# VectorE's order in the front and at the output projection, six slots for modulation rows, and context parts sooner, in a two-layer diffusion backbone on eight cores

## The edit

VectorE's order: in the front, one or two more dot products stand ahead of each low part; at the output projection, pair 6's normalization goes ahead of pair 7's second maximum, and pair 7's goes one low part sooner. The jobs 16 to 45 use a ring of six slots (the two new ones lie where the context row, the lambdas and later the rotary table `trig` stand, so `trig` is loaded after job 46 instead of in the midst). 56 jobs instead of 50 precede the pairs; pair 0 has none between its key chunks (4 before), pairs 1 and 2 have one fewer each. ScalarE modulates the context segment after the copy of values step 9 instead of step 11. At the end of stage C, VectorE splits two parts of the next stage ahead instead of three.

```diff
--- before.py
+++ after.py
@@ -93,12 +93,13 @@
 
 
 JOBS = [("ctx", j) for j in range(FIRST)] + [("x", j) for j in range(FIRST, NADA)]
-JOBS_SEG = {2: (1, 1, 1), 3: (1, 1, 2), 4: (1, 1, 0)}
-JOBS_V = 50
-
-JOBS_STEP = [(0, 4, 4), (1, 2, 4), (1, 2, 4), (1, 2, 3), (1, 2, 3), (1, 2, 3), (1, 2, 3), (0, 0, 0)]
-
-RING_V, RING_P, RING_LAST = (0, 1, 2, 3), (0, 1, 3), (0, 1)
+JOBS_SEG = {2: (1, 1, 1), 3: (1, 1, 2), 4: (4, 1, 0)}
+JOBS_V = 56
+
+JOBS_STEP = [(0, 0, 4)] + [(1, 2, 3)] * 6 + [(0, 0, 0)]
+
+RING_V, RING_WIDE, RING_P, RING_LAST = (0, 1, 2, 3), (0, 1, 2, 3, 4, 5), (0, 1, 3), (0, 1)
+WIDE_FROM, WIDE_TO = FIRST, FIRST + 30
 RING_SWITCH = JOBS_V + sum(JOBS_STEP[0])
 RING_SWITCH_LAST = RING_SWITCH + sum(sum(n) for n in JOBS_STEP[1:6])
 
@@ -107,7 +108,8 @@
 
     places, last, fills = [], {}, {}
     for n in range(len(JOBS)):
-        ring, start = ((RING_V, 0) if n < RING_SWITCH else (RING_P, RING_SWITCH) if n < RING_SWITCH_LAST else
+        ring, start = ((RING_V, 0) if n < WIDE_FROM else (RING_WIDE, WIDE_FROM) if n < WIDE_TO else
+                       (RING_V, WIDE_TO) if n < RING_SWITCH else (RING_P, RING_SWITCH) if n < RING_SWITCH_LAST else
                        (RING_LAST, RING_SWITCH_LAST))
         place = ring[(n - start) % len(ring)]
         places.append((place, fills.get(place, 0), last.get(place)))
@@ -151,7 +153,7 @@
 PRAW_PLACE = praw_places()
 ROWS_BEHIND = 40
 
-AHEAD_HI, AHEAD_LO = {"O": 3, "F": 3, "C": 3}, {"O": 2, "F": 2, "C": 3}
+AHEAD_HI, AHEAD_LO = {"O": 3, "F": 3, "C": 3}, {"O": 2, "F": 2, "C": 2}
 
 
 def wait(eng, sem, value):
@@ -218,7 +220,7 @@
         cctx_row = at("c_ctx_row", [P, D], 168)
         lamv = at("lam_in", [P, 4, DH], 174)
         trig = at("trig", [P, 2, T], 168)
-        ada = [at(f"ada_ring{s}", [P, D], kb) for s, kb in enumerate((176, 180, 196, 200))]
+        ada = [at(f"ada_ring{s}", [P, D], kb) for s, kb in enumerate((176, 180, 196, 200, 168, 172))]
         raw = [at(f"w_raw{n}", [P, D], kb) for n, kb in enumerate((184, 188))]
         raw_sq = [at(f"w_raw_sq{n}", [P, D], kb) for n, kb in enumerate((160, 164))]
         raw_wv = [at(f"w_raw_wv{n}", [P, D], kb) for n, kb in enumerate((152, 156))]
@@ -282,7 +284,7 @@
         rows_in = [sem(f"rows_in{n}") for n in range(4)]
         ada0_in = [sem(f"ada0_in{s}") for s in range(FIRST // 2)]
         seg_in = [sem(f"seg_in{s}") for s in range(NSEG)]
-        ada_in = [sem(f"ada_in{s}") for s in range(4)]
+        ada_in = [sem(f"ada_in{s}") for s in range(len(RING_WIDE))]
         raw_in = [sem(f"raw_in{s}") for s in range(8)]
         praw_in = [sem(f"praw_in{s}") for s in range(max(PRAW_FIRST) + 1)]
 
@@ -467,6 +469,10 @@
                 place, _, before = JOB_PLACE[n]
                 if before is not None:
                     sp.wait_ge(job_done, FIRST + before + 1)
+                else:
+
+                    wait(sp, job_done, FIRST + FIRST if place == 4 else 0)
+                    wait(sp, lam_sum, 2 if place == 5 else 0)
                 sp.dma_start(ada[place][:], a["w_adaT"][JOBS[n][1]]).then_inc(ada_in[place], 16)
 
             sp.dma_start(c_line[:], a["c_lines"]).then_inc(c_in, 16)
@@ -487,14 +493,13 @@
             sp.dma_start(ident, a["ident"]).then_inc(ident_in, 16)
 
             sp.wait_ge(job_done, FIRST_ORDER.index(3) + 1)
-            for n in range(24):
+            for n in range(WIDE_TO + 4):
                 load_job(n)
 
-            sp.wait_ge(job_done, FIRST + FIRST)
-            sp.wait_ge(y_ready, NSEG)
+            sp.wait_ge(job_done, FIRST + WIDE_TO)
             sp.wait_ge(lam_sum, 2)
             sp.dma_start(trig[:], a["trig"]).then_inc(trig_in, 16)
-            for n in range(24, len(JOBS)):
+            for n in range(WIDE_TO + 4, len(JOBS)):
                 load_job(n)
 
             sp.wait_ge(job_done, FIRST + len(JOBS))
@@ -926,11 +931,11 @@
             load_raw(act, 10)
             load_raw(act, 11)
             split_hi(8)
-            for g in range(8, 12):
+            for g in range(8, 10):
                 v_copy(g)
             h_parts(NSEG - 1)
             load_raw(act, 12)
-            for g in range(12, 17):
+            for g in range(10, 17):
                 v_copy(g)
             split_hi(9)
             split_hi(10)
@@ -1197,12 +1202,13 @@
             normalize(1)
             first_dots(4, 8)
             pair_mods(1)
-            first_dots(8, 9)
+            first_dots(8, 10)
             h_low(0, 1, 2)
-            first_dots(9, 12)
+            first_dots(10, 12)
             pair_mods(2)
+            first_dots(12, 14)
             h_low(0, 2, 3)
-            first_dots(12, 16)
+            first_dots(14, 16)
             pair_mods(3)
             h_low(0, 3, 4)
 
@@ -1358,8 +1364,8 @@
 
             post_lo_upto(1)
             maximum(NPAIR - 1, 0)
+            out_norm(NPAIR - 2)
             maximum(NPAIR - 1, 1)
-            out_norm(NPAIR - 2)
             out_low(NPAIR - 2)
 
 
@@ -1451,9 +1457,9 @@
                     dve.wait_ge(gates_ready, len(ST))
                     gate_diag(s)
                     difference(NPAIR - 1)
+                    post_lo_upto(4)
+                    out_norm(NPAIR - 1)
                     post_lo_upto(5)
-                    out_norm(NPAIR - 1)
-                    post_lo_upto(6)
                     out_low(NPAIR - 1)
                     post_lo_upto(s["q_end"] + AHEAD_LO[s["kind"]])
                     gate_diag(ST[s["s"] + 1])
```

## The computation

```python
mod_x = (silu_c @ w_ada[i] + b_ada[i])[:, None, :]   # six rows: shift, scale, gate, twice
mod_c = silu_cc @ w_ada[i] + b_ada[i]
...
hx = modulate(rms_norm(x, g_mix_pre[i]), sh_m, sc_m)
if is_attn:    # layer 0: 8 head pairs, latent and context keys in one softmax
    hc = modulate(rms_norm(ctx, g_mix_pre[i]), csh_m, csc_m)
    yx, yc = diff_attention(hx, hc, j, i, ang_row, ang_col, ctx_live, ...)
else:          # layer 1: gated token MLP on chunks of 128
    yx = chunk_mlp(hx, j, w_uv, b_uv, g_sgu, b_sgu, w_spatial, b_spatial, w_cmlp_out)
x = x + g_m * rms_norm(yx, g_mix_post[i])
fx = swiglu(modulate(rms_norm(x, g_ffn_pre[i]), sh_f, sc_f), i, w_ffn_in, w_ffn_out)
x = x + g_f * rms_norm(fx, g_ffn_post[i])
```

## The kernel as it stood

| What | Value |
|---|---|
| time, median of 2 runs | 696.96 us (696.23 to 697.69) |
| the profiled execution's own time | 696.32 us |
| its span on the slowest core | 694.5 us |
| spans of the eight cores | 683.3 to 694.5 us |
| PE / PEld / DVE / ACT / POOL busy | 634.5 / 508.1 / 503.3 / 312.6 / 99.3 us |
| DMA | 170.13 MB, mean 245 GB/s |
| chain that ended last | PE 48%, issue 20%, DVE 14%, DMA 12% |
| `DMA ada_ring<-in_w_adaT` in that chain | 10% |

### Profiler output for the unedited kernel

How to read it: one execution, slowest core, us unless ns; L and a number is a source line. 1 busy time by engine, 2 the same in 40 slices (tenths; PEclk the granted TensorE clock), 3 DMA queues, 4 the chain that set the end, 5 groups by cost and what they waited for, 6 DMA issues and landing times.

```text
span 694.5 us, 7376 instructions; the slowest of 8 cores (683.3 to 694.5 us)
## 1 busy us (share of the span) xinstructions
PE 634.5 (91%) x2708; PEld 508.1 (73%) x2708; DVE 503.3 (72%) x694; ACT 312.6 (45%) x398; POOL 99.3 (14%) x62
## 2 busy tenths in 40 slices
PE   7489999999839999999998889999998986999996
PEld 4367778888737888889786667788876755678885
DVE  2785885546599888979775965777957595677782
ACT  4454731313202322332234765566647275556670
POOL 0250152006212132411301100000000100000000
PEclk9779988888877888889899988888888896888889
DMA  8995498499985754764356697999894689599940
GB/s 270 335 338 183 114 296 266 139 286 310 305 265 178 243 169 138 238 212 156 122 177 232 214 325 261 313 335 347 304 325 190 242 275 330 183 284 342 347 177 30
DMA packets 34582, 170.13 MB, mean 245 GB/s; under 512 B 3697, under 2 KB 4081, under 8 KB 23281
## 3 DMA queue, kind: packets, MB, share of 16 engines
q1 hardware_dynamic: 31122, 158.12, 68.8%
q10 hardware_dynamic: 3424, 11.54, 5.3%
HBM read 169.11 MB, written 0.52 MB: 244 GB/s over the span
## 4 chain that ended last, share of the span: by engine, by line
PE 48%; issue 20%; DVE 14%; DMA 12%; ACT 3%; POOL 3%; SPq 0%; DVEq 0%; POOLq 0%; ACTq 0%
DMA ada_ring<-in_w_adaT 10%; PE ps L550 8%; PE ps L552 8%; PE ps L551 8%; DVE ada_ring L1145 4%; PE ps L628 4%; PE ps L629 3%; PE ps L630 3%; PE ps L560 2%; PE ps L721 2%; DMA x_seg<-in_x_segs 2%; PE ps L644 2%; PE ps L608 2%; DVE post_split L1310 2%; POOL wv_split L1529 1%
## 5 line engine op out<-in xcount | busy, mean ns | idle before, releaser
L1310 DVE TENSOR_TENSOR post_split<-post_raw,post_split 128x2048 fp32r<-128x2048 f32 x76 | 171.3, 2288 | 40.5 <-ACT post_split L996 40.5
L996 ACT ACTIVATE post_split<-post_raw 128x2048 fp32r<-128x2048 f32 x76 | 142.4, 1908 | 14.2 <-PE ps L552 14.2
L550 PE MATMUL ps<-post_split,hT 128*128 128x512 f32 x184 | 81.8, 445 | 0.0
L551 PE MATMUL ps<-post_split,hT 128*128 128x512 f32 x184 | 79.1, 430 | 0.0
L550 PE MATMUL ps<-wv_split,h_all 128*128 128x512 f32 x160 | 69.6, 435 | 10.2 <-POOL h_all L1535 6.0
L552 PE MATMUL ps<-post_split,hT 128*128 128x512 f32 x184 | 78.9, 429 | 0.0
L628 PE MATMUL ps<-h_all,wqk_split 128*128 128x512 f32 (+1 forms) x192 | 74.9, 390 | 0.8 <-DVE small L1289 0.8
L630 PE MATMUL ps<-h_all,wqk_split 128*128 128x512 f32 (+1 forms) x192 | 73.3, 382 | 0.0
L629 PE MATMUL ps<-h_all,wqk_split 128*128 128x512 f32 (+1 forms) x192 | 73.3, 382 | 0.0
L551 PE MATMUL ps<-wv_split,h_all 128*128 128x512 f32 x160 | 67.9, 425 | 0.0
L552 PE MATMUL ps<-wv_split,h_all 128*128 128x512 f32 x160 | 67.9, 424 | 0.0
(11 more groups left out here) (152 smaller groups left out, 1065.1 us busy)
## 6 DMA issues: line engine op xcount, KB each, us to landing
post_raw<-in_w_post SPq DMA_DIRECT2D x82, 1024.0 KB, 12.5
ada_ring<-in_w_adaT SPq DMA_DIRECT2D x96, 512.0 KB, 5.8
ada_first<-in_w_adaT SPq DMA_DIRECT2D x8, 1024.0 KB, 21.1
w_raw<-in_w_qk ACTq DMA_DIRECT2D x16, 512.0 KB, 6.7
x_seg<-in_x_segs SPq DMA_DIRECT2D x5, 1024.0 KB, 18.8
w_raw<-in_w_v SPq DMA_DIRECT2D x4, 512.0 KB, 18.7
row<-in_rows SPq DMA_DIRECT2D x4, 512.0 KB, 10.5
w_raw_wv<-in_w_v SPq DMA_DIRECT2D x2, 512.0 KB, 21.5
```

The costliest lines, as they stand in the source:

```text
L550: pe.matmul(acc_, x_hi, w_hi_, start=first and n == 0, stop=False)
L551: pe.matmul(acc_, x_hi, w_lo_, start=False, stop=False)
L996: act.activation(pws[:, split_slot(q), 0], praw[place][:], ACT.Copy).then_inc(p_hi, 1)
L1310: dve.tensor_tensor(pws[:, n, 1], praw[PRAW_PLACE[q][0]][:], pws[:, n, 0].bitcast(F32), ALU.subtract).then_inc(p_lo, 1)
```

## On the chip

Change in run time: -2.4%.

The changed kernel takes 678.96 us (median of 11 runs, 676.85 to 688.61), the kernel before, on the same chip, 695.98 us (10 runs): ratio 0.9764, 95% interval 0.9744 to 0.9783. By this ratio it is 16.4 us less, where 8.0 us and 689.0 us were forecast, with a range down to 684.5 us. The medians lie 17.0 us apart, but some executions of either kernel fell in a slower state of the chip, and the ratio leaves these out.

What follows compares the result with a forecast made beforehand. TensorE was taken as busy without a gap through most of the values' stage and the pairs, but waiting twice for VectorE between them. Savings of 4.6 + 0 + 1.2 + 2.2 = 8.0 us gave 689.0 us, range 684.5 to 694.5.

Steps and rivals of the forecast that it cites:

- the first gap: TensorE's 6.47 us wait for VectorE before the second query; 56 jobs end about when 50 did, so 0 gained.
- The second gap: TensorE's 6.63 us wait before pair 0's first scores; taking out four VectorE jobs brings them 4.6 us nearer, 2 us stay.
- the prediction's way to slower: DMA does not fill the space, six rows cost 11.4 us before the second query; 8.0 becomes a 3.4 us loss, 700.4 us.
- The late part: VectorE's order at the output projection, about 1.2 us, and one low part fewer at stage C's end, 2.2 us.
- The front: The dots' order before the values' stage saves VectorE and TensorE 1 to 2 us, swallowed by the wait before the second query.

## Review

### Why the prediction missed: right places, and a DMA taken for full that was not

**The main cause of the measured gain** is that TensorE hardly waits any more between the values' stage and the pairs. In the mean of the eight cores its idle time from its first query to the query of pair 2 fell from 10.4 to 0.9 us, and its matmuls on that way ran 3.4 us faster. Of the 15.6 us that the last matmul comes sooner, 11.2 are there when the query of pair 2 starts. The waits were for VectorE, which now has 56 jobs done sooner than it had 50 done before (its first query comes at 187.4 instead of 191.7 us) and none of the four jobs that stood between its first and its second query.

Two edits pay for the six jobs more. That was shown by undoing them on chips with a TensorE clock of 0.96. With both undone the ratio to the kernel before is 0.9944 and VectorE's first query stands at 198.0 us; on the same chip it is 0.9828 and 193.0 with only the sooner context parts, and 0.9803 and 192.4 with only the six slots. With both, on another chip of that clock, it is 0.9677 and 189.1.

**The step that failed: the first gap.** The prediction said that 56 jobs end about when 50 did, so the wait of 6.47 us before the second query stays. It priced a row of 512 KB at 1.9 us, by a window of 188 GB/s at a DMA share of 0.67, and counted no room behind 139 us, where the share was 0.98. Both were too low. On core 7 the DMA moved 4.5 MB more than before from 115 to 139 us, which is 8.6 rows where the prediction counted 6.4, and another 0.9 MB or 1.7 rows from 139 to 156 us, where the rate went from 287 to 339 GB/s at 0.99 (estimates from the windows' rates). The four slots had held the rate down: on one chip, with the context parts late and all else of the change, the DMA moved 296 GB/s from 139 to 156 us with four slots and 329 with six (mean of the cores), and a row took 1.95 and 1.71 us. The kernel before itself moved 319 GB/s from 100 to 115 us on core 7, so a better rate than 280 stood in its trace. The Trainium skill, HBM Reference, section Specifications (TRN2), puts the bandwidth of a core at about 358 GB/s when both cores of a pair stream. The trace agrees that 287 GB/s was no ceiling: 339 is 5% under that figure, 287 is 20% under it.

VectorE's jobs ended 4.3 us sooner and TensorE's second query came 2.9 us sooner; there TensorE's own work became the limit. How much of this miss belongs to the slots alone is not shown on the measured chip, for the sooner context parts gave more there: the 21st job starts at 121.1 instead of 131.4 us, on a chip of clock 0.96 at 121.0 instead of 128.3. On that chip 56 jobs ended 0.5 us before 50 did. So the date that this step forecast failed at the clock of 0.85 and held at 0.96; its price of a row was too high at both.

**The second gap: mechanism right, size low.** The prediction took 4.6 us for four jobs at 1.14 us each. From the second query to the first scores TensorE needed 6.3 us less (12.6 to 6.3). VectorE's way from its first to its second query went from 12.5 to 6.7 us, so 5.8 and not 4.6. On two of the eight cores before it took 11.1 us, so there the four jobs were worth 4.4. On the other six it took 12.3 to 13.2 us, for one operation on the second key chunk took 1.9 to 2.9 us instead of 0.7, and each time it ended 0.5 to 0.6 us after a split on GpSimd did. Core 7 before:

```profile
205.25 2.34 POOL L1529 TENSOR_TENSOR wqk_split<-w_raw,wqk_split 128x1024 fp32r<-128x1024 f32 x1 [19.22 <-ACT wqk_split L837]
...
205.29 2.85 DVE L1273 TENSOR_TENSOR k_pair<-rope_partner,cos_part 128x512 f32<-128x512 f32 x1
```

After the change the split falls beside a job behind the second query in all eight cores, and that job takes 3.4 us instead of 1.22, at no cost to TensorE. So 1.4 of the 5.8 us (mean of the cores) hang on where the split falls, which the prediction did not look at. That the two disturb each other is read from these coincidences and was not tried.

**Left out of the sum: what TensorE does behind a gap.** Another 2.1 us came between the first scores and the query of pair 2, where TensorE had no gap in either kernel. On core 7 the twelve score matmuls took 4.41 us behind a wait of 6.63 and 2.42 us behind one of 0.68. Before, the granted clock was 0.50 from 208.49 to 212.50 us, which is the level of 1.2 GHz; after, it was 1.00 from 195.99 to 198.40 us, which is 2.4 GHz. So the gap cost its own length and then two microseconds. The Trainium skill, TensorE: Matmul & The Clock Gate, section What's actually happening, says that activity releases the clock and idleness throttles it; the trace agrees, 4.41 against 2.42 us for the same matmuls. On the other hand the values' stage itself ended 1.8 us later after the change (TensorE's first query at 174.4 instead of 172.6 us). TensorE had no idle time from 115 to 156 us in either kernel, but a granted clock of 0.81 on all eight cores from 126 to 156 us, where it had been 0.85 to 0.87 up to 139 us and 0.81 to 0.86 behind; what lowered it stays open.

**Taking the four jobs out is not enough.** The prediction's 4.6 us assumed that a wait shortened is time gained. With the four jobs only moved behind the second query, and 50 ahead as before, the first scores came 6.2 us sooner and the time stayed (ratio 0.9998, 0.9962 to 1.0035): the first maximum came later, and TensorE waited 4.72 us for the exponentials. In the change the four jobs left the pairs altogether, four jobs stand behind the second query as before, and no such wait came.

**The pairs: a term put at nothing.** The prediction gave no worth to the six jobs that leave the pairs. At the measured clock that was nearly right, 0.5 us. At 0.96 the way from the query of pair 2 to the last pair's scores took 144.0 us with 50 jobs ahead and 139.4 with 56. This also answers the prediction's way to slower, in which the six rows cost 11.4 us ahead of the first gap and the kernel loses 3.4 us: with no room made for them they cost 9.6 us there on one chip, and the kernel still took 0.9944 (0.9923 to 0.9966) of the time before.

**The late part: right.** Forecast 1.2 us at the output projection and 2.2 us at stage C's end, measured 1.7 and 2.3. With this part put back on a chip of clock 0.96, the two stretches took 2.2 and 2.5 us longer, though the times (0.9738 and 0.9677) lie within each other's intervals. GpSimd's power for the last normalization took 0.55 us, with VectorE's splits done by then, and 2.47 us before, beside them; TensorE's wait of 1.63 us is gone.

```profile
376.13 0.55 POOL L1559 TENSOR_TENSOR small<-small 128x1 f32<-128x1 f32 x1
...
545.59 6.69 DVE L1316 TENSOR_TENSOR post_split<-post_raw,post_split 128x2048 fp32r<-128x2048 f32 x3
552.20 0.68 DVE L1387 TENSOR_TENSOR y_gated<-ps,gate_row 128x512 f32<-128x512 f32 x1
```

```profile
392.81 2.47 POOL L1553 TENSOR_TENSOR small<-small 128x1 f32<-128x1 f32 x1
...
573.75 0.68 DVE L1381 TENSOR_TENSOR y_gated<-ps,gate_row 128x512 f32<-128x512 f32 x1
```

The first fence is after, the second before. At stage C's end three splits of 6.69 us together stand ahead of the residual (`y_gated`) instead of four of 8.88, and the residual follows at once in both. ScalarE's last square before was done at 571.0 us, where the prediction wrote 571.1; nothing hangs on it.

**The front: nothing found.** The prediction had its 1 to 2 us swallowed by the first gap. With the front's old order, and ring, context and jobs as changed, VectorE's first query stood at 188.8 us, with the new order at 188.3, and the times (0.9767 and 0.9738) lie within each other's intervals.

Together, from the traces before and after: 2.9 (first gap) + 6.2 (second) + 2.1 (slow matmuls behind it) + 0.5 (pairs) + 1.7 (output projection) - 0.1 (feed-forward) + 2.3 (stage C's end) = 15.6 us at the last matmul. The prediction had 0 + 4.6 + 0 + 0 + 1.2 + 0 + 2.2. It also read only the slowest core, where the two waits were 13.1 us; in the mean of all cores the idle time was the 10.4 us named above.

### What to carry to other kernels

Price freed DMA room by the best rate in GB/s that the trace shows anywhere for this kind of load, not by scaling a window to a busy share of 1: from 139 to 156 us shares of 0.96 and 1.00 went with 300 and 337 GB/s in the mean of the cores. Where an engine's work is fed by loads, two more slots and one less stall of the consumer each bought time here, and they nearly added up. Before counting a removed wait as gained, follow the engine that was waited for to its next deadline: work that was only moved behind it came back here as the next wait.

### What the runs showed of the hardware

- DMA busy share and rate part ways: 287 GB/s at 0.98 and 339 GB/s at 0.99 on the same core over the same stretch (139 to 156 us, before and after), and 291 at 0.96 and 329 at 1.00 with four and six slots in the mean of the cores of another chip.
- The load of the rotary table (1 MB) within the ring's stream costs VectorE one wait of 4.61 us after the change, where single rows cost 0.2 to 1.7 (before the change that wait was 4.69 us, at 144.74 us):

```profile
167.53 1.22 DVE L1150 CUSTOM_DVE_ANT_0 ada_ring<-ada_ring,ps 128x1024 f32<-128x1024 f32 x1 [0.57 <-DMA ada_ring<-in_w_adaT]
...
173.37 1.22 DVE L1150 CUSTOM_DVE_ANT_0 ada_ring<-ada_ring,ps 128x1024 f32<-128x1024 f32 x1 [4.61 <-DMA ada_ring<-in_w_adaT]
```

- Beside a GpSimd split of 128x1024, operations of VectorE took longer: 1.9 to 2.9 us instead of 0.7 on six cores before, a job 3.4 us instead of 1.22 on all eight after.
- Where the granted clock is higher (0.96 against 0.85), TensorE is ready sooner and VectorE is not. TensorE's idle time from its first query to that of pair 2 was 18.3 us there before the change and 12.5 after (one trace each, mean of the cores at the higher clock), where it was 10.4 and 0.9 at 0.85. The gain came in other places, 4.6 us of it among the pairs. Whether the change is worth more there is not shown: the ratios are 0.9677 (0.9596 to 0.9758) and 0.9764 (0.9744 to 0.9783), and the two intervals overlap.
